# RMS norms of a two-block model: sums of squares, roots and inverses as columns over tokens

## The chip, the cores and the metric

The kernel runs on one core of a Trainium2 chip. The metric is the device time of one execution in microseconds. A core has five engines with queues of their own, which meet through semaphores: TensorE (PE in the profile; its weight loads are PEld), VectorE (DVE), ScalarE (ACT), GpSimd (POOL) and SyncE (SP, which issues the DMAs). TensorE's clock is granted at one of two levels, 1.2 or 2.4 GHz; the profile writes them as 0.50 and 1.00.

## What is computed

Two transformer blocks over 512 tokens of width 1024, in float32. The norms that the change touches are all of this form:

```python
def _rmsnorm(x, g):
    xf = x.astype(jnp.float32)
    y = xf * lax.rsqrt(jnp.mean(xf * xf, axis=-1, keepdims=True) + EPS)
    return (y * g.astype(jnp.float32)).astype(x.dtype)

h = _rmsnorm(x, g_mix[l])                      # "mix": 512 tokens, then h @ w_in
kv = _rmsnorm(mem, g_mem[l]) @ w_mem_kv[l]     # "mem": 256 tokens
x = x + mixed @ w_out[l]
u = _rmsnorm(x, g_mlp[l]) @ w_ff1[l]           # "mlp": 512 tokens
x = x + jnp.square(jax.nn.relu(u)) @ w_ff2[l]

hc = ada_norm(xc, norm1_g[l], sh1c, sc1c)      # "ctx": 256 tokens of context
hx = ada_norm(x, norm1_g[l], sh1, sc1)         # "tokens": 512, ahead of the four mixers
x = x + g2 * conv_ffn(ada_norm(x, norm2_g[l], sh2, sc2), p)   # "ffn": 512
return rmsnorm(x, final_norm_g)                # "final": 512
```

Around them stand stick-breaking attention, an mLSTM and cross-attention in the first block, and pooling, Fourier, Hyena and neighbourhood mixers in the second. Seven norms in all go through one class.

## The kernel before

**Layout.** Activations lie transposed in SBUF: features on the 128 partitions in 8 tiles (`KT`), tokens along the free axis (512, or 256 for mem and ctx). [...]

**Weights.** They are streamed in chunks of 128x1024 into four slots. SP fetches a chunk (L204), ACT rounds it to a high part (`split_high`, L220), POOL subtracts to get the low part (`split_low`, L225), and PE multiplies: three products of 512 columns for each of the 8 tiles, high by high, low by high and high by low. `tile_unit` (L245 to L247) does one chunk, `group_unit` (L263 to L265) does four chunks tile by tile, so that it can begin as soon as the first tile of the normed activations is there.

**A norm** is an object of the class `Norm` with one step for each engine. `square` (ACT, L296) squares one of the 8 tiles into one of two buffers (four at tokens). `add` (PE, L304) multiplies a 128x128 matrix of ones by the squares and accumulates over the 8 tiles, so that a bank of PSUM holds each token's sum on all 128 partitions; in float32 a product runs in two passes. `root` (ACT) loads the table for the root (L308) and takes it over the whole 128 x n (L311). `invert` (DVE, L317) takes the reciprocal of 128 x n in place. `scale` (DVE, L323) multiplies a tile by gain and inverse; `high` (ACT, L329 or L331) and `low` (DVE, L338 or L340) split the result, and PE waits for the low part of tile k.

**What sets the order.** Every engine's program is written out by hand, stage by stage, and each engine runs its queue in that order. At the start, ACT squares the eight tiles, takes the root, splits three chunks, makes the first high tile and splits the fourth. In the cross-attention stage (`x_in_pe`) the loop over four heads `h` has two weight tiles each, then a group of small products for a modulation vector (`mod_units`, L376; `mod_turn`, L390), then at h=1 and h=2 four adds of mem each, then the sums of the query norms (L905, products of one column). In `out_pe` the first four weight tiles are one group; behind it stand four adds of ctx, one of mlp, four of ctx and two of mlp in a row, then weight tile 4, and then one mlp add behind each tile. At tokens and final the first four adds stand together between two dense weight tiles in the middle of the stage, and the other four at its end; at ffn three stand early and one at the end.

Of the kernel before, what the change touches and what calls it, by code (L numbers as in the profile page):

```python
# [10 lines left out]
P = 128  # L11
# [109 lines left out]
def program(nc, t):  # L121
# [8 lines left out]
    def signal(name, step=1):  # L130
# [24 lines left out]
    loads = ["consts", "cols", "x0", "x1", "x2", "x3", "mem", "x_again", "ctx", "feats", "filt_w1", "filt_w2", "filt_w3", "window",  # L155
             "counts0", "counts1", "pool_w", "cs64", "hide", "bias"]
    got = {name: signal(f"in_{name}", 16) for name in loads}
    stored = [signal(f"out_done{i}", 16) for i in range(4)]
# [91 lines left out]
    def group_unit(q, names, hi, lo, ready, cols=S):  # L250

        e, held = q.e, [begin(*name) for name in names]
        order = [(k, i) for k in range(2) for i in range(3)] + [(0, 3), (1, 3)] + [(k, i) for k in range(2, KT - 2) for i in range(4)]
        order += [(k, i) for i in range(4) for k in range(KT - 2, KT)]
        for k, i in order:
            b, (wh, wl), w = slot_bank(*names[i]), held[i], slice(k * P, (k + 1) * P)
            out = bank[b][:, 0:cols]
            q.wait_ge(*ready(k))
            if k == 0:
                q.wait_ge(*lo_made.at(*names[i]))  # L260
                q.wait_ge(*emptied(b))
                fill(b, *names[i])
            e.matmul(out, wh[:, w], hi[:, k, 0:cols], start=(k == 0), stop=False)  # L263
            e.matmul(out, wh[:, w], lo[:, k, 0:cols], start=False, stop=False)  # L264
            last = e.matmul(out, wl[:, w], hi[:, k, 0:cols], start=False, stop=(k == KT - 1))  # L265
            if k == KT - 1:
                last.then_inc(*used.up(*names[i]))
# [16 lines left out]
        i.then_inc(*used.up(*name))  # L284


    class Norm:
        def __init__(self, name, src, n, at, bufs=2, sums=7):
            self.name, self.src, self.n, self.bank, self.bufs = name, src, n, sums, bufs
            self.sq = [place(f"{name}_sq{i}", at + i * n / 256, [P, n]) for i in range(bufs)]  # L290
            self.r = place(f"{name}_r", at + bufs * n / 256, [P, n])

        def square(self, q, k):
            if k >= self.bufs:
                q.wait_ge(*norm_pe.at(self.name, k - self.bufs))
            q.e.activation(self.sq[k % self.bufs][:], self.src[:, k, 0:self.n], ACT.Square).then_inc(*norm_act.up(self.name, "sq", k))  # L296

        def add(self, q, k):
            q.wait_ge(*set_dve.at("ones"))
            q.wait_ge(*norm_act.at(self.name, "sq", k))  # L300
            if k == 0:
                q.wait_ge(*emptied(self.bank))
                fill(self.bank, self.name, "sum")
            q.e.matmul(bank[self.bank][:, 0:self.n], ones[:], self.sq[k % self.bufs][:], start=(k == 0),  # L304
                       stop=(k == KT - 1)).then_inc(*norm_pe.up(self.name, k))

        def root(self, q):
            q.e.preload_act_table(ACT.Sqrt)  # L308
            q.wait_ge(*set_dve.at("eps"))
            q.wait_ge(*norm_pe.at(self.name, KT - 1))  # L310
            q.e.activation(self.r[:], bank[self.bank][:, 0:self.n], ACT.Sqrt, bias=epsc, scale=1.0 / D).then_inc(*norm_act.up(self.name, "root"))  # L311
            take(norm_act, self.name, "sum")

        def invert(self, q):
            q.wait_ge(*got["cols"].at("in"))
            q.wait_ge(*norm_act.at(self.name, "root"))
            q.e.reciprocal(self.r[:], self.r[:]).then_inc(*norm_dve.up(self.name, "r"))  # L317

        def scale(self, q, k, gain):
            q.wait_ge(*norm_dve.at(self.name, "r"))  # L320
            if k >= self.bufs:
                q.wait_ge(*norm_dve.at(self.name, "lo", k - self.bufs))
            q.e.scalar_tensor_tensor(self.sq[k % self.bufs][:], self.src[:, k, 0:self.n], gain, self.r[:], ALU.mult,  # L323
                                     ALU.mult).then_inc(*norm_dve.up(self.name, "scaled", k))

        def high(self, q, k, hi, shift=None):
            q.wait_ge(*norm_dve.at(self.name, "scaled", k))
# [97 lines left out]
    def start_pe(q):  # L425
        for k in range(KT):
            norm_mix.add(q, k)
        group_unit(q, [("sbq", i) for i in range(4)], hhi, hlo, norm_mix.tile)
        for name in [("sbq", i) for i in range(4, KT)] + [("sbk", i) for i in range(KT)]:
            tile_unit(q, name, slot_bank(*name), hhi, hlo)  # L430
        for half in range(2):
            for n in range(4):
                rows_unit(q, ("sbv", half, n), 0, TT, hhi, hlo, 2 * n, 512)

    def start_act(q):
        for k in range(KT):
# [654 lines left out]
    norm_ctx, norm_mlp = Norm("ctx", ctx, M, 160, sums=6), Norm("mlp", resid, S, 172)  # L1091
# [26 lines left out]
    def out_act(q):  # L1118
# [21 lines left out]
        for b in range(2):  # L1140
# [2 lines left out]
            take(ctx_act, "ctxk", b)  # L1143
            split_high(q)
        split_high(q)
        q.wait_ge(*used.at("ctxv", 1))
        for tt in range(MT):
            q.e.activation(vctx[:, tt, :], bank[2 + tt][:, 0:MIX], ACT.Copy).then_inc(*ctx_act.up("v", tt))
# [33 lines left out]
    norm_tokens = Norm("tokens", resid, S, 182, bufs=4, sums=3)  # L1182

    def down_unit(q, name, n, nk, b0, hi, lo):

# [68 lines left out]
    def mlp_dve(q):  # L1254
        e = q.e
        for half in range(2):
            for u in range(HALF):
                i, p = HALF * half + u, u % 2
                q.wait_ge(*norm_dve.at("mlp", "r"))
# [3 lines left out]
                e.scalar_tensor_tensor(fr[p][:], bank[ff1_bank(i)][:], 0.0, norm_mlp.r[:], ALU.max, ALU.mult).then_inc(*u_dve.up("relu", i))  # L1263
# [784 lines left out]
    def ffn_dve(q):  # L2048
# [31 lines left out]
                take(v_dve, "down", g, "down", o)  # L2080
        norm_final.invert(q)
        for k in range(KT):
            q.wait_ge(*norm_dve.at("final", "r"))
            q.wait_ge(*used.at("down", 1, FFN_TILES // 2 - 1))
            e.scalar_tensor_tensor(result[:, k, :], resid[:, k, :], col("final_g", k), norm_final.r[:], ALU.mult, ALU.mult).then_inc(*out_dve.up("out", k))


    def tensor_program(q):
# [75 lines left out]
    def sync_program(q):  # L2164
        for i in range(4):
            fetch(q, f"x{i}", x0[:, 2 * i:2 * i + 2, :], t["xT"][:, 2 * i:2 * i + 2, :])
        fetch(q, "cols", cols[:], t["cols"])
        load_chunks(q, SLOTS)
        fetch(q, "consts", consts[:], t["consts"])
# [273 lines left out]
```

## Time and profile before

| | us |
|---|---|
| median of 3 runs | 2377.77 |
| lowest and highest run | 2377.45, 2378.32 |
| profiled execution, its own time | 2374.24 |
| its span, first to last instruction | 2372.5 |
| PE busy in it | 2233.7 |
| DVE, ACT, POOL busy in it | 775.1, 855.2, 877.7 |

The mean granted TensorE clock of the profiled execution is 0.972 of full speed. A span of an engine is busy time of its own instructions; PE's weight loads are a group by themselves and overlap its products. In the timelines below, equal instructions that follow each other are merged into one row with a count.

### The profile page before, as it was taken

The page shows a single profiled execution, that of the slowest core. Times are in us where ns is not written, and L with a number is a line of the kernel's source. Part 1 is how long each engine was busy: PE and PEld are TensorE (multiplying, and loading weights), DVE is VectorE, ACT ScalarE, POOL GpSimd, SP SyncE. Part 2 cuts the span into 40 slices and gives each one's busy share as a digit, 9 for nine tenths or more (in the row PEclk, how much of TensorE's full clock was granted, in tenths as well). Part 3 has the DMA queues.
Part 4 walks back from the last instruction along what each step waited for, and adds up shares of the span by engine and source line. Part 5 has one row for each costly group of instructions (what it writes and reads, how often), then busy time and mean ns, then how long its engine had stood idle before and what let it go on. Part 6 is the DMA issues. An engine that isn't in the chain of part 4 may idle for free.

```text
span 2372.5 us, 24298 instructions
## 1 busy us (share of the span) xinstructions
PE 2233.7 (94%) x10224; PEld 1789.4 (75%) x10224; DVE 775.1 (33%) x1108; ACT 855.2 (36%) x1248; POOL 877.7 (37%) x364
## 2 busy tenths in 40 slices
PE   6999999999998999999999979977799998999997
PEld 4877778877786777788888857766588876788886
DVE  3001112943312335421021056355622323633201
ACT  4235553435423434433133232343322223333321
POOL 3431224442232615344444422422244442444442
PEclk8999999999898999999999989999899999999999
DMA  4322232231523422433323212311133322333331
GB/s 147 102 68 107 88 112 94 89 89 71 172 104 124 133 90 98 151 111 103 98 89 100 78 66 94 121 63 54 59 102 98 98 90 62 98 97 98 98 98 45
DMA packets 61987, 228.75 MB, mean 96 GB/s; under 512 B 6996, under 2 KB 7380, under 8 KB 61366
## 3 DMA queue, kind: packets, MB, share of 16 engines
q1 hardware_dynamic: 61878, 227.19, 29.4%
q8 instruction: 81, 1.33, 0.2%
q14 instruction: 28, 0.23, 0.0%
HBM read 225.07 MB, written 2.10 MB: 96 GB/s over the span
## 4 chain that ended last, share of the span: by engine, by line
PE 85%; DVE 9%; ACT 4%; issue 1%; DMA 1%; POOL 0%; DVEq 0%; ACTq 0%
PE bank L245 15%; PE bank L246 15%; PE bank L247 15%; PE bank L1198 4%; PE bank L1197 4%; PE bank L1196 4%; DVE ml_acc L694 2%; PE bank L263 2%; PE bank L264 2%; PE bank L265 2%; PE bank L281 2%; PE bank L283 2%; PE bank L282 2%; PE bank L304 2%; PE bank L485 1%
## 5 line engine op out<-in xcount | busy, mean ns | idle before, releaser
L225 POOL TENSOR_TENSOR wlo<-raw,whi 128x1024 fp32r<-128x1024 f32 x360 | 877.5, 2443 | 1460.3 <-ACT whi L220 1460.2
L245 PE MATMUL bank<-hhi,whi 128*128 128x512 f32 x1440 | 569.4, 395 | 2.8 <-DVE gu L2072 2.0
L246 PE MATMUL bank<-hlo,whi 128*128 128x512 f32 x1440 | 563.4, 391 | 0.0
L247 PE MATMUL bank<-hhi,wlo 128*128 128x512 f32 x1440 | 563.3, 391 | 0.0
L220 ACT ACTIVATE whi<-raw 128x1024 fp32r<-128x1024 f32 x360 | 378.1, 1054 | 482.5 <-PE bank L1198 205.4
L245 PEld LDWEIGHTS bank<-hhi,whi 128*128 128x128 f32 x1440 | 272.4, 189 | 63.7 <-issue 6.2
L246 PEld LDWEIGHTS bank<-hlo,whi 128*128 128x128 f32 x1440 | 272.3, 189 | 57.4 <-issue 1.5
L247 PEld LDWEIGHTS bank<-hhi,wlo 128*128 128x128 f32 x1440 | 272.1, 189 | 57.2
L1196 PE MATMUL bank<-ff_uhi,whi 128*128 128x512 f32 x256 | 100.0, 391 | 0.0
L1197 PE MATMUL bank<-ff_ulo,whi 128*128 128x512 f32 x256 | 99.6, 389 | 0.0
L1198 PE MATMUL bank<-ff_uhi,wlo 128*128 128x512 f32 x256 | 99.6, 389 | 0.0
L263 PE MATMUL bank<-hhi,whi 128*128 128x512 f32 x128 | 53.4, 417 | 27.3 <-DVE hlo L340 13.1
L534 DVE SCALAR_TENSOR_TENSOR sb_sp<-bank,sb_tmp 128x512 f32<-128x512 f32 (+3 forms) x32 | 13.5, 483 | 172.6 <-ACT sb_tmp L509 172.6
L1196 PE MATMUL bank<-ffn_hi,whi 128*128 128x512 f32 x176 | 68.9, 391 | 0.0
L1197 PE MATMUL bank<-ffn_lo,whi 128*128 128x512 f32 x176 | 68.5, 389 | 0.0
L1198 PE MATMUL bank<-ffn_hi,wlo 128*128 128x512 f32 x176 | 68.5, 389 | 0.0
L1271 DVE TENSOR_TENSOR resid<-bank,resid 128x512 f32<-128x512 f32 x16 | 11.1, 692 | 162.4 <-PE bank L1198 162.4
L1991 DVE SCALAR_TENSOR_TENSOR resid<-bank,mod,resid 128x512 f32<-128x512 f32 x16 | 12.0, 751 | 155.9 <-PE bank L1198 115.8
L281 PE MATMUL bank<-whi,hhi 128*128 128x512 f32 (+1 forms) x160 | 59.2, 370 | 2.5 <-ACT ml_pad L644 1.8
L694 DVE SCALAR_TENSOR_TENSOR ml_acc<-ml_pad,cols,ml_acc 128x512 f32<-128x512 f32 x48 | 60.2, 1255 | 1.7
L283 PE MATMUL bank<-wlo,hhi 128*128 128x512 f32 (+1 forms) x160 | 58.9, 368 | 0.0
L282 PE MATMUL bank<-whi,hlo 128*128 128x512 f32 (+1 forms) x160 | 58.9, 368 | 0.0
(455 smaller groups left out, 3458.8 us busy)
## 6 DMA issues: line engine op xcount, KB each, us to landing
raw<-in_stream_dram SPq DMA_DIRECT2D x408, 512.0 KB, 3.6
x<-in_xT_dram SPq DMA_DIRECT2D x4, 512.0 KB, 5.2
resid<-in_xT_dram SPq DMA_DIRECT2D x1, 2048.0 KB, 7.4
out_dram<-result SPq DMA_DIRECT2D x4, 512.0 KB, 2.6
na_bias<-in_rpb_dram SPq DMA_DIRECT2D x1, 1792.0 KB, 7.3
x_mem<-in_memT_dram SPq DMA_DIRECT2D x1, 1024.0 KB, 4.9
ctx<-in_ctxT_dram SPq DMA_DIRECT2D x1, 1024.0 KB, 9.6
consts<-in_consts_dram SPq DMA_DIRECT2D x1, 704.0 KB, 10.7
```

The costliest lines, as they stand in the source:

```text
L220: q.e.activation(whi[c % SLOTS][:], raw[c % SLOTS][:], ACT.Copy).then_inc(*hi_made.up(*NAMES[c]))
L225: q.e.tensor_tensor(wlo[c % SLOTS][:], raw[c % SLOTS][:], whi[c % SLOTS][:].bitcast(F32), ALU.subtract).then_inc(*lo_made.up(*NAMES[c]))
L245: e.matmul(out, wh[:, w], hi[:, k, 0:cols], start=(k == 0), stop=False)
L246: e.matmul(out, wh[:, w], lo[:, k, 0:cols], start=False, stop=False)
L247: i = e.matmul(out, wl[:, w], hi[:, k, 0:cols], start=False, stop=(k == KT - 1))
L281: e.matmul(out, hi[:, k, tok], wh[:, w], start=(k == 0), stop=False)
L282: e.matmul(out, lo[:, k, tok], wh[:, w], start=False, stop=False)
L283: i = e.matmul(out, hi[:, k, tok], wl[:, w], start=False, stop=(k == KT - 1))
L694: e.scalar_tensor_tensor(acc[p][:], pad[p][:, tap:tap + S], col("conv_w", i + 16 * tap), acc[p][:], ALU.mult, ALU.add).then_inc(*ml_dve.up ...
L1196: e.matmul(bank[b][:], wh[:, w], hi[:, k, :], start=(k == 0), stop=False)
L1197: e.matmul(bank[b][:], wh[:, w], lo[:, k, :], start=False, stop=False)
L1198: i = e.matmul(bank[b][:], wl[:, w], hi[:, k, :], start=False, stop=(k == nk - 1))
```

## The change

**Sums.** `add` no longer multiplies ones by the squares. For each group of 128 tokens `tt`, the squares of those tokens are the weights and one column of ones is what is streamed, so the sum of 128 tokens lands as a column over 128 partitions. An add of 512 tokens is four products of one column in place of one of 512.

**Root and inverse.** They work on 128x4 (128x2 at mem and ctx) in place of 128x512 (128x256). The load of the root's table goes from just ahead of the root to just ahead of square 4.

**Spread.** DVE multiplies the identity by each column (`diag`, 128x128 each), and a new step on PE, `spread`, multiplies ones by these diagonals, which puts each token's inverse on all partitions, in a PSUM bank. `scale` reads it there. For mlp, ACT copies it to SBUF (`mlp_r`).

**Order.** At the start ACT splits one chunk ahead of the root and the others later, and PE's first group begins with two tiles of chunk 0, then chunk 1. SP fetches the identity by itself ahead of the other constants.

```diff
     class Norm:
         def square(self, q, k):
             if k >= self.bufs:
                 q.wait_ge(*norm_pe.at(self.name, k - self.bufs))
+            if k == KT // 2:
+                q.e.preload_act_table(ACT.Sqrt)
             q.e.activation(self.sq[k % self.bufs][:], self.src[:, k, 0:self.n], ACT.Square).then_inc(*norm_act.up(self.name, "sq", k))
...
-            q.e.matmul(bank[self.bank][:, 0:self.n], ones[:], self.sq[k % self.bufs][:], start=(k == 0),
-                       stop=(k == KT - 1)).then_inc(*norm_pe.up(self.name, k))
+            for tt in range(self.toks):
+                i = q.e.matmul(bank[self.bank][:, tt:tt + 1], self.sq[k % self.bufs][:, tt * P:(tt + 1) * P], ones[:, 0:1],
+                               start=(k == tt == 0), stop=(k == KT - 1), skip_group_check=True)
+            i.then_inc(*norm_pe.up(self.name, k))
 
         def root(self, q):
-            q.e.preload_act_table(ACT.Sqrt)
             q.wait_ge(*set_dve.at("eps"))
             q.wait_ge(*norm_pe.at(self.name, KT - 1))
-            q.e.activation(self.r[:], bank[self.bank][:, 0:self.n], ACT.Sqrt, bias=epsc, scale=1.0 / D).then_inc(*norm_act.up(self.name, "root"))
+            q.e.activation(self.col[:, 0:self.toks], bank[self.bank][:, 0:self.toks], ACT.Sqrt, bias=epsc, scale=1.0 / D).then_inc(*norm_act.up(self.name, "root"))
...
-            q.e.reciprocal(self.r[:], self.r[:]).then_inc(*norm_dve.up(self.name, "r"))
+            q.e.reciprocal(self.col[:, 0:self.toks], self.col[:, 0:self.toks]).then_inc(*norm_dve.up(self.name, "inverse"))
+            q.wait_ge(*norm_dve.at(self.name, "inverse"))
+            q.wait_ge(*got["ident"].at("in"))
+            for tt in range(self.toks):
+                q.e.tensor_scalar(self.diag[:, tt, :], ident, self.col[:, tt:tt + 1], None, ALU.mult).then_inc(*norm_dve.up(self.name, "diag", tt))
+
+        def spread(self, q):
+            for tt in range(self.toks):
+                q.wait_ge(*norm_dve.at(self.name, "diag", tt))
...
+                i = q.e.matmul(self.r[:, tt * P:(tt + 1) * P], ones[:], self.diag[:, tt, :], start=(tt == 0), stop=True, skip_group_check=True)
+            i.then_inc(*norm_pe.up(self.name, "spread"))
...
     def start_pe(q):
         for k in range(KT):
             norm_mix.add(q, k)
-        group_unit(q, [("sbq", i) for i in range(4)], hhi, hlo, norm_mix.tile)
+        norm_mix.spread(q)
+        group_unit(q, [("sbq", i) for i in range(4)], hhi, hlo, norm_mix.tile, first=GROUP_AT_START)
...
+        split_high(q)
         norm_mix.root(q)
-        split_high(q, LEAD)
+        split_high(q)
         for k in range(KT):
             norm_mix.high(q, k, hhi)
-            if k == 0:
+            if k in (0, 2):
                 split_high(q)
...
+            if h == 3:
+                norm_mem.spread(q)
             q.wait_ge(*x_act.at("q squared", h, 1))
...
+            if i == 4:
+                norm_ctx.spread(q)
             if i:
                 norm_mlp.add(q, i - 1)
         norm_mlp.add(q, KT - 1)
         for b in range(2):
             q.wait_ge(*norm_ctx.tile(KT - 1))
             tile_unit(q, ("ctxk", b), b, chi, clo, cols=M)
+        norm_mlp.spread(q)
...
         filters = filters_pe(q)
+        norm_tokens.spread(q)
...
+        norm_ffn.spread(q)
         group_unit(q, order[:4], hhi, hlo, norm_ffn.tile)
...
         for k in range(4, KT):
             norm_final.add(q, k)
+        norm_final.spread(q)
```

**Where instructions stand.** First PE's queue in `out_pe`, behind the last products of the first group of weight tiles (`L265` before) and ahead of weight tile 4 (`L245` before); `ctx_sq` and `mlp_sq` are the buffers of squares. Before:

```order
L265 MATMUL bank<-mixhi,wlo_58 128x512
L304 MATMUL bank<-ctx_sq_138,ones 128x256
L304 MATMUL bank<-ctx_sq_139,ones 128x256
L304 MATMUL bank<-ctx_sq_138,ones 128x256
L304 MATMUL bank<-ctx_sq_139,ones 128x256
L304 MATMUL bank<-mlp_sq_141,ones 128x512
```

After:

```order
L268 MATMUL bank<-mixhi,wlo_58 128x512
L316 MATMUL bank<-ones,ctx_sq_138 128x1 x2
L316 MATMUL bank<-ones,ctx_sq_139 128x1 x2
L316 MATMUL bank<-ones,ctx_sq_138 128x1 x2
L316 MATMUL bank<-ones,ctx_sq_139 128x1 x2
L316 MATMUL bank<-ones,mlp_sq_141 128x1 x4
```

Each add stays where it stood and is now two or four products of one column; the six adds behind these change in the same way.

Then ACT's queue at h=2 of the cross-attention stage, from the split of a weight chunk (`whi`) to the root of the query norms (`L947` before). Before:

```order
L220 ACTIVATE whi_56<-raw_52 128x1024
L296 ACTIVATE mem_sq_128<-x_mem 128x256
L296 ACTIVATE mem_sq_129<-x_mem 128x256
L296 ACTIVATE mem_sq_128<-x_mem 128x256
L296 ACTIVATE mem_sq_129<-x_mem 128x256
L308 ACT_TABLE_LOAD
L311 ACTIVATE mem_r<-bank,small 128x256
L947 ACTIVATE small<-bank,small 128x4
```

After:

```order
L220 ACTIVATE whi_56<-raw_52 128x1024
L306 ACT_TABLE_LOAD
L307 ACTIVATE mem_sq_128<-x_mem 128x256
L307 ACTIVATE mem_sq_129<-x_mem 128x256
L307 ACTIVATE mem_sq_128<-x_mem 128x256
L307 ACTIVATE mem_sq_129<-x_mem 128x256
L323 ACTIVATE small<-bank,small 128x2
L978 ACTIVATE small<-bank,small 128x4
```

The load of the table has moved ahead of four squares for which PE's adds wait.

Last, DVE's queue at the start of the kernel. Before:

```order
L317 RECIPROCAL mix_r<-mix_r 128x512
L323 SCALAR_TENSOR_TENSOR mix_sq_70<-x_68,cols,mix_r 128x512
L323 SCALAR_TENSOR_TENSOR mix_sq_71<-x_68,cols,mix_r 128x512
L338 TENSOR_TENSOR hlo<-mix_sq_70,hhi 128x512
L323 SCALAR_TENSOR_TENSOR mix_sq_70<-x_68,cols,mix_r 128x512
```

After:

```order
L329 RECIPROCAL small<-small 128x4
L333 TENSOR_SCALAR mix_diag<-consts,small 128x128 x4
L348 SCALAR_TENSOR_TENSOR mix_sq_70<-x_68,cols,bank 128x512
L348 SCALAR_TENSOR_TENSOR mix_sq_71<-x_68,cols,bank 128x512
L365 TENSOR_TENSOR hlo<-mix_sq_70,hhi 128x512
```

The reciprocal is over four columns, four diagonals stand behind it, and the scales read the inverse from a bank.

## Rows read from the trace of the kernel before

**Rows 1.** The page: the engines' busy time, and the chain that ended last.

```profile
PE 2233.7 (94%) x10224; PEld 1789.4 (75%) x10224; DVE 775.1 (33%) x1108; ACT 855.2 (36%) x1248; POOL 877.7 (37%) x364
...
PE 85%; DVE 9%; ACT 4%; issue 1%; DMA 1%; POOL 0%; DVEq 0%; ACTq 0%
```

**Rows 2.** The waits of PE: total us, times, longest.

```profile
PE bank L263 <- DVE hlo L340: 13.1, 2, 6.6
...
PE bank L263 <- DVE x_memlo L338: 7.2, 1, 7.2
...
PE bank L304 <- ACT mem_sq L296: 2.8, 2, 1.4
```

**Rows 3.** Timeline of the start: start, duration, work, count [idle before, releaser].

```profile
5.58 9.21 PE L304 MATMUL bank<-mix_sq,ones 128*128 128x512 f32 x16 [5.58 <-ACT mix_sq L296]
...
15.71 3.35 DVE L317 RECIPROCAL mix_r<-mix_r 128x512 f32<-128x512 f32 x1 [14.69 <-ACT mix_r L311]
16.63 10.16 POOL L225 TENSOR_TENSOR wlo<-raw,whi 128x1024 fp32r<-128x1024 f32 x4 [16.19 <-ACT whi L220]
...
27.39 0.80 PE L263 MATMUL bank<-hhi,whi 128*128 128x512 f32 x1 [12.61 <-DVE hlo L338]
```

**Rows 4.** Timeline of mem at h=2.

```profile
730.53 2.34 PE L304 MATMUL bank<-mem_sq,ones 128*128 128x256 f32 x8 [1.42 <-ACT mem_sq L296]
...
732.13 1.28 ACT L308 ACT_TABLE_LOAD   x1
732.70 1.84 PE L905 MATMUL bank<-ones,x_sq 128*128 128x1 f32 x16
733.43 0.47 ACT L311 ACTIVATE mem_r<-bank,small 128x256 f32<-128x256 f32 x1
...
736.02 0.99 PE L390 MATMUL bank<-cols,mod_row_x 128*128 128x2 f32 x4 [1.47 <-DVE mod_row_x L384]
```

**Rows 5.** Windows, PE: length, busy (instructions), granted clock, DMA share, GB/s.

```profile
712.70:716.90 4.20, 4.13 (x28) 1.00 1.00 398
717.00:722.00 5.00, 5.00 (x24) 1.00 0.16 62
732.70:736.00 3.30, 1.85 (x17) 1.00 0.84 329
736.10:742.90 6.80, 6.80 (x18) 0.50 0.00 1
1575.80:1579.10 3.30, 1.54 (x6) 1.00 0.00 0
```

**Rows 6.** Timeline of ctx in `out_pe`: its two groups of four adds.

```profile
967.89 2.34 PE L304 MATMUL bank<-ctx_sq,ones 128*128 128x256 f32 x8 [1.29 <-ACT ctx_sq L296]
...
971.27 2.33 PE L304 MATMUL bank<-ctx_sq,ones 128*128 128x256 f32 x8 [0.19 <-ACT ctx_sq L296]
```

**Rows 7.** Timeline: four passes of two columns at half clock.

```profile
636.16 1.01 PE L390 MATMUL bank<-cols,mod_row 128*128 128x2 f32 x4 [0.59 <-DVE mod_row L384]
```

**Rows 8.** Timeline of tokens, from the second four adds to the first group.

```profile
1367.81 3.59 PE L304 MATMUL bank<-tokens_sq,ones 128*128 128x512 f32 x8
...
1371.44 0.69 ACT L311 ACTIVATE tokens_r<-bank,small 128x512 f32<-128x512 f32 x1 [0.78 <-PE bank L304]
...
1373.15 2.34 POOL L225 TENSOR_TENSOR wlo<-raw,whi 128x1024 fp32r<-128x1024 f32 x1 [6.98 <-ACT whi L220]
...
1377.90 0.80 PE L263 MATMUL bank<-hhi,whi 128*128 128x512 f32 x1 [6.50 <-DVE hlo L340]
```

**Rows 9.** Timeline of ffn's first product and of final's reciprocal.

```profile
1986.23 0.79 PE L263 MATMUL bank<-hhi,whi 128*128 128x512 f32 x1 [6.59 <-DVE hlo L340]
...
2360.52 3.35 DVE L317 RECIPROCAL final_r<-final_r 128x512 f32<-128x512 f32 x1 [3.40 <-ACT final_r L311]
```

**Rows 10.** Lines of small operations: count, ns min/median/max, first and last start.

```profile
L947 ACT ACTIVATE small<-bank,small x4: 247/264/265, 699.0 to 756.4; 128x4 f32<-128x4 f32 x4
...
L1074 DVE RECIPROCAL small<-small x4: 179/180/180, 821.0 to 886.1; 128x4 f32<-128x4 f32 x4
...
L1077 DVE TENSOR_SCALAR x_p<-x_p,small x16: 348/350/2503, 821.3 to 887.1; 128x256 f32<-128x256 f32 x16
```

More of the change, by code:

```diff
@@ L154, in program @@
     out_dve = signal("out_dve")
-    loads = ["consts", "cols", "x0", "x1", "x2", "x3", "mem", "x_again", "ctx", "feats", "filt_w1", "filt_w2", "filt_w3", "window",
+    loads = ["ident", "consts", "cols", "x0", "x1", "x2", "x3", "mem", "x_again", "ctx", "feats", "filt_w1", "filt_w2", "filt_w3", "window",
              "counts0", "counts1", "pool_w", "cs64", "hide", "bias"]
@@ L248, in tile_unit, with group_unit @@
         i.then_inc(*used.up(*name))
-    def group_unit(q, names, hi, lo, ready, cols=S):
+    GROUP_FIRST = [(k, i) for k in range(2) for i in range(3)] + [(0, 3), (1, 3)]
+    GROUP_AT_START = [(0, 0), (1, 0), (0, 1), (1, 1), (2, 0), (2, 1), (0, 2), (1, 2), (2, 2), (3, 0), (3, 1), (3, 2), (0, 3), (1, 3), (2, 3), (3, 3)]
+    def group_unit(q, names, hi, lo, ready, cols=S, first=GROUP_FIRST):
         e, held = q.e, [begin(*name) for name in names]
-        order = [(k, i) for k in range(2) for i in range(3)] + [(0, 3), (1, 3)] + [(k, i) for k in range(2, KT - 2) for i in range(4)]
+        order = first + [(k, i) for k in range(len(first) // 4, KT - 2) for i in range(4)]
         order += [(k, i) for i in range(4) for k in range(KT - 2, KT)]
@@ L284, in rows_unit, with __init__ @@
         i.then_inc(*used.up(*name))
+    NORM_COLS = {"mix": 164, "mem": 168, "ctx": 172, "mlp": 176, "tokens": 180, "ffn": 232, "final": 236}
     class Norm:
-        def __init__(self, name, src, n, at, bufs=2, sums=7):
-            self.name, self.src, self.n, self.bank, self.bufs = name, src, n, sums, bufs
+        def __init__(self, name, src, n, at, bufs=2, sums=7, spread=7):
+            self.name, self.src, self.n, self.bank, self.bufs, self.to, self.toks = name, src, n, sums, bufs, spread, n // P
             self.sq = [place(f"{name}_sq{i}", at + i * n / 256, [P, n]) for i in range(bufs)]
-            self.r = place(f"{name}_r", at + bufs * n / 256, [P, n])
+            self.diag = place(f"{name}_diag", at + bufs * n / 256, [P, n // P, P])
+            self.r = bank[spread][:, 0:n]
+            self.col = small[:, NORM_COLS[name]:NORM_COLS[name] + TT]
         def square(self, q, k):
@@ L316, in invert @@
             q.wait_ge(*norm_act.at(self.name, "root"))
-            q.e.reciprocal(self.r[:], self.r[:]).then_inc(*norm_dve.up(self.name, "r"))
+            q.e.reciprocal(self.col[:, 0:self.toks], self.col[:, 0:self.toks]).then_inc(*norm_dve.up(self.name, "inverse"))
[6 more added lines that the diff above has]
+                q.wait_ge(*norm_dve.at(self.name, "diag", tt))
+                if tt == 0:
+                    q.wait_ge(*emptied(self.to))
+                    fill(self.to, self.name, "r")
+                i = q.e.matmul(self.r[:, tt * P:(tt + 1) * P], ones[:], self.diag[:, tt, :], start=(tt == 0), stop=True, skip_group_check=True)
+            i.then_inc(*norm_pe.up(self.name, "spread"))
         def scale(self, q, k, gain):
-            q.wait_ge(*norm_dve.at(self.name, "r"))
+            q.wait_ge(*norm_pe.at(self.name, "spread"))
             if k >= self.bufs:
                 q.wait_ge(*norm_dve.at(self.name, "lo", k - self.bufs))
-            q.e.scalar_tensor_tensor(self.sq[k % self.bufs][:], self.src[:, k, 0:self.n], gain, self.r[:], ALU.mult,
+            q.e.scalar_tensor_tensor(self.sq[k % self.bufs][:], self.src[:, k, 0:self.n], gain, self.r, ALU.mult,
                                      ALU.mult).then_inc(*norm_dve.up(self.name, "scaled", k))
+            if k == KT - 1:
+                take(norm_dve, self.name, "r")
         def high(self, q, k, hi, shift=None):
@@ L1090, in program @@
     kctx, vctx = place("kctx", 198.25, [P, 2, M]), place("vctx", 200.25, [P, MT, MIX])
-    norm_ctx, norm_mlp = Norm("ctx", ctx, M, 160, sums=6), Norm("mlp", resid, S, 172)
+    norm_ctx, norm_mlp = Norm("ctx", ctx, M, 160, sums=6, spread=6), Norm("mlp", resid, S, 172)
+    mlp_r = place("mlp_r", 178, [P, S])
     def out_pe(q):
@@ L1145, in out_act @@
         split_high(q)
+        q.wait_ge(*norm_pe.at("mlp", "spread"))
+        q.e.activation(mlp_r[:], norm_mlp.r, ACT.Copy).then_inc(*norm_act.up("mlp", "r"))
+        take(norm_act, "mlp", "r")
         q.wait_ge(*used.at("ctxv", 1))
@@ L1181, in program @@
     ft = [place(f"ff_t{i}", 172 + 2 * i, [P, S]) for i in range(2)]
-    norm_tokens = Norm("tokens", resid, S, 182, bufs=4, sums=3)
+    norm_tokens = Norm("tokens", resid, S, 182, bufs=4, sums=3, spread=4)
     def down_unit(q, name, n, nk, b0, hi, lo):
@@ L1258, in mlp_dve @@
                 i, p = HALF * half + u, u % 2
-                q.wait_ge(*norm_dve.at("mlp", "r"))
+                q.wait_ge(*norm_act.at("mlp", "r"))
                 q.wait_ge(*used.at("ff1", i))
@@ L1262, in mlp_dve @@
                     q.wait_ge(*u_act.at("square", i - 2))
-                e.scalar_tensor_tensor(fr[p][:], bank[ff1_bank(i)][:], 0.0, norm_mlp.r[:], ALU.max, ALU.mult).then_inc(*u_dve.up("relu", i))
+                e.scalar_tensor_tensor(fr[p][:], bank[ff1_bank(i)][:], 0.0, mlp_r[:], ALU.max, ALU.mult).then_inc(*u_dve.up("relu", i))
                 take(u_dve, "ff1", i)
@@ L2082, in ffn_dve @@
         for k in range(KT):
-            q.wait_ge(*norm_dve.at("final", "r"))
+            q.wait_ge(*norm_pe.at("final", "spread"))
             q.wait_ge(*used.at("down", 1, FFN_TILES // 2 - 1))
-            e.scalar_tensor_tensor(result[:, k, :], resid[:, k, :], col("final_g", k), norm_final.r[:], ALU.mult, ALU.mult).then_inc(*out_dve.up("out", k))
+            e.scalar_tensor_tensor(result[:, k, :], resid[:, k, :], col("final_g", k), norm_final.r, ALU.mult, ALU.mult).then_inc(*out_dve.up("out", k))
     def tensor_program(q):
@@ L2166, in sync_program @@
             fetch(q, f"x{i}", x0[:, 2 * i:2 * i + 2, :], t["xT"][:, 2 * i:2 * i + 2, :])
+        fetch(q, "ident", consts[:, 0, :], t["consts"][:, 0, :])
         fetch(q, "cols", cols[:], t["cols"])
         load_chunks(q, SLOTS)
-        fetch(q, "consts", consts[:], t["consts"])
+        fetch(q, "consts", consts[:, 1:len(CONSTS), :], t["consts"][:, 1:len(CONSTS), :])
         load_through(q, "ml_proj", KT - 1)
```

## Prediction, made before the changed kernel ran

> **What bounds the kernel now.** I read the page first: PE is busy for 94% of the span and holds 85% of the chain that ended last [rows 1]. So a norm costs time only where PE waits for it, where its own products stand in PE's queue, or where it changes TensorE's clock. The waits of PE give the first [rows 2]: 13.1 us in two gaps (tokens, ffn) for the first `hlo` tile, 2.8 us for `mem_sq`; the start has one of 12.61 [rows 3]. The timelines show what fills a gap: after the adds come root (0.69), reciprocal of 128x512 (3.35), scale, high, low [rows 3, 8]. The windows show the third way, and I think it decides: at 732.70 PE ran 16 one-column products and one other in 1.85 of 3.30 us, and its next 6.80 us, solid with 512-column products, ran at granted clock 0.50, that is 1.2 instead of 2.4 GHz [rows 5]. At 1575.80 PE was busy for even less of a stretch as long (1.54 us), but with products of 512 and 256 columns, and the clock stood at 1.00 [rows 5]. One-column products keep PE busy, but they seem not to hold its clock.
>
> **Products of the sums.** Before, an add of 512 tokens is two passes of 512 columns, 8 of them in 3.59 us, so about 0.43 each and 0.86 an add [rows 8]. After, it is four products of one column, 8 passes. Such passes exist: 16 in 1.84 us at full clock, 0.115 each, so 0.92 an add [rows 4]; at half clock four passes of a like kind take 1.01 us, about 0.21 each beside the tail of the last, so 1.71 an add [rows 7]. The work is the same at full clock and double at half clock, since the 128 columns of weights now are the work. What is lost is 512 streamed columns per pass.
>
> **Price of a fall.** The 6.80 us of half-rate products after 732.70 would be 3.4 at full rate [rows 5]: a fall costs 3.4 us when dense work follows.
>
> **Start.** Adds began at 5.58 and took 9.21; the clock rose inside them [rows 3]. With one column it stays low: 8 x 1.71 = 13.7, so sums are ready near 19.3, 4.5 later. Then root on four columns 0.26, reciprocal 0.18 [rows 10], four diagonals, last spread product at half clock 0.43 (two passes at twice 0.107, the 128-column share of the 512-column pass), handoffs 0.4. A diagonal of 128x128 I put at 0.2, between 0.18 for 4 columns and 0.35 for 256 [rows 10], four at 0.8. Together 2.1 in place of root and reciprocal with 4.04 [rows 3, 8]. So `r` comes near 21.4, 2.3 late. PE's 27.39 was late for another cause: DVE's scales and lows stood beside POOL's four products from 16.63 to 26.79 [rows 3]. Scale now reads `r` from PSUM and chunk 0 alone comes first, so the first product may start near 24.7, but the second k tile's low meets POOL's next product and PE stands until about 27.8. Taken: -0.6, with -3 and +3 as ends.
>
> **Mem, h=1 and h=2.** At h=1 the stretch from 712.70 held 4.13 of 4.20 us of PE work, half of it the dense adds, and the clock stayed 1.00 after it [rows 5]. After the change all of it is one-column products: I expect a fall, +3.4. At h=2 the clock falls already. There the table load of 1.28 moves from behind square 7 to ahead of square 4 [rows 4]; PE waits 1.42 for that square, so it is on the path: +1.3. Cold adds cost +1.3 (16 passes x 0.1, less some under squares). Against it, PE's later wait of 1.47 for `mod_row_x`, which stood in DVE's queue behind the reciprocal of 128x256, goes: -1.5 [rows 4]. Net +1.1. Mem's spread at h=3 lies ahead of a wait of 7.2 us for `x_memlo` [rows 2], whose high half stands in ACT's queue behind splits of chunks still on their way: nothing; without that cover it is 0.43.
>
> **Ctx and mlp.** The table load again goes ahead of square 4 of ctx, where PE waited only 0.19 [rows 6]: 1.28, of which about 0.5 runs under slower products, +0.8. Two ctx groups and three mlp adds become 56 passes; I take 32 of them at half clock, 3.3 more, and the dense tile behind them falls with them, +3.4. Together +7.5 (ends 1 and 10). The two spreads are new on PE with nothing to hide them: 4 and 8 passes x 0.107 = 0.43 + 0.86, +1.3. Mlp's root and reciprocal were off PE's path and stay so; its copy on ACT too.
>
> **Tokens, ffn, final, first halves.** Four adds (ffn three) stand in a row between dense tiles, about 3.4 us. If that makes the clock fall it costs 3.4; dense work stands on both sides, so I take half: +1.7, +1.3, +1.7.
>
> **Tokens, ffn, final, gaps.** Before, PE stood 6.50 and 6.59 [rows 8, 9]. Root and reciprocal, 4.04, become 2.1: -2.0. But POOL's product starts 1.02 after root's end (1373.15 against 1372.13) [rows 8], and the last diagonal ends about there. One tensor_scalar that started beside a POOL product took 2.503 in place of 0.35 [rows 10]. Between -2.0 and +0.3 I take -1.3 at tokens, and +0.3 for its second four adds at 0.92 against 0.86: -1.0. At ffn one add is left and 0.1 of table load goes: -1.5. At the end, where the reciprocal's 3.35 is bare [rows 9] and no POOL product stands: -2.0 + 0.3 for adds: -1.6, rounded for a cold spread.
>
> **Sum.** -0.6 + 3.4 + 1.1 + 7.5 + 1.3 + (1.7 + 1.3 + 1.7) + (-1.0 - 1.5 - 1.6) = +13.3 us. On the profiled execution's 2374.24 this is 2387.5; that execution lies 0.15% under the median of the three, so on their footing 2377.8 + 13.3 = **2391**, slower by 0.56%.
>
> **A page that prices the table higher.** The load takes 1.28 and root starts 0.02 behind it [rows 4]. The Trainium skill, "ScalarE: Activation LUTs", What ACT_TABLE_LOAD costs, gives about 2.7 us with a drain; the trace here does not show the drain. By it, mem and ctx would pay 1.4 more each, near 2394.
>
> **Rivals.**
> (1) One-column products hold the clock, as a busy PE would. Then adds cost 0.92 everywhere, and the short chain counts in full: start -5 (sums at 14.8 as before, `r` 2 us sooner, table load gone from the path, one whole POOL product less ahead of the first low), ctx with the table in front +1.6, mem -0.7, spreads +1.3, tokens -1.8, ffn -2.2, final -2.1: -9, near **2369**, faster. For it: 732.70 also has an idle 1.47, so the fall there may be the idling's. Against it: 1575.80, where PE idled more and nothing fell [rows 5]. It decides once a run of adds that is solid on PE is followed by clock 1.00. The Trainium skill, "TensorE: Matmul & The Clock Gate", What's actually happening, has the clock set by how busy PE has been; read for PE's busy time, that is this rival. 0.12.
> (2) The clock falls only where PE also idles (start, mem, ctx) and not in the first halves: 13.3 - 4.7 = +8.6, near **2386**. 0.22.
> (3) Diagonals fall behind POOL's product at start, tokens and ffn, each 2.3 dearer than I took off, near +7 together: **2398**. Point of decision: the last diagonal starting after POOL. 0.13.
> (4) The move hardly costs: ctx falls for a shorter stretch, and first halves don't: +3 or less, **2380**. 0.08.
>
> **How the numbers follow.** My forecast has 0.45, (1) 0.12, (2) 0.22, (3) 0.13, (4) 0.08. About 0.2% (4.8 us) is what a measurement of this kernel tells from no change: 2373.0 to 2382.5. Faster is (1), 0.12; same is (4) and the low edge of (2), 0.11; slower the rest, 0.77. The range leaves out (1) and the far side of (3), some 0.18: 2379 to 2400.
>
> **What would show it.** PEclk after the adds at 717, 975 and 33 us: 0.50 there bears me out, 1.00 is rival (1). At ctx PE should wait about 1 us for `ctx_sq` 4 behind the table load. The gaps at tokens and ffn should be 4.5 to 5.3 us; near 7 is rival (3). Mean granted clock should fall from 0.972 to about 0.965. The sum is wrong if the start lies over 3 us from 27.4, since that is its least certain place.

## The result, and the profile after

The changed kernel takes 2389.0 us (median of 5 runs, 2387.26 to 2390.43). Before, it took 2377.45 us beside it (5 runs). The ratio is 1.0056, with a 95% interval of 1.0044 to 1.0067: slower by 0.56%. The prediction was 2391. The profiled execution took 2390.43 us with a span of 2388.7, at a mean granted clock of 0.968 against 0.972.

The two profiled executions are 16.2 us apart, more than the medians (11.55). Executions of one kernel spread over 3 to 7 us in these comparisons, and these two lie near opposite ends: after's is the slowest of its five, before's is close to the fastest of its own. So what I read below, term by term, sums to 16.2, and a part of it is difference between executions. Over the later comparisons the kernel before had medians of 2374.3 to 2374.95, which would make the change worth about 14 us.

The page of after, the engines' busy time and the chain that ended last [rows 1]:

```profile
PE 2266.7 (95%) x10544; PEld 1844.1 (77%) x10544; DVE 761.3 (32%) x1132; ACT 853.1 (36%) x1249; POOL 876.2 (37%) x364
...
PE 85%; DVE 8%; ACT 4%; issue 1%; DMA 1%; POOL 0%; DVEq 0%; SPq 0%; ACTq 0%
```

PE is busy for 33 us more than before, in a span 16 us longer. DVE lost 14 us of busy time: its reciprocals are 19 us shorter, and the 24 new diagonals take 7 of that back. So the waits got shorter by 17 us and the work on PE longer by 33. The waits of PE show the first part [rows 2]:

```profile
PE bank L266 <- DVE hlo L367: 4.8, 2, 2.4
PE bank L266 <- DVE x_memlo L365: 4.5, 2, 4.3
...
PE bank L316 <- ACT mem_sq L307: 4.3, 2, 2.8
PE bank L266 <- DVE hlo L365: 3.8, 2, 2.2
...
PE bank L316 <- ACT ctx_sq L307: 3.0, 2, 1.7
```

The two gaps of tokens and ffn fell from 13.1 us to 4.8, plus about 0.9 each for the first diagonal ahead of the spread. The waits for `mem_sq` and `ctx_sq` grew (longest 1.4 to 2.8, and 1.3 to 1.7), since the table now loads ahead of square 4. The second part is in the windows of PE (length, busy with its instructions, granted clock, DMA share, GB/s), at mem h=1, at ctx and at tokens:

```profile
713.00:719.10 6.10, 6.03 (x36) 0.68 0.84 281
719.20:721.80 2.60, 2.60 (x7) 0.50 0.21 84
...
975.40:982.30 6.90, 6.90 (x33) 0.50 0.19 68
982.30:988.00 5.70, 5.70 (x15) 0.50 0.00 0
...
1345.20:1348.90 3.70, 3.70 (x35) 1.00 0.29 117
1349.00:1353.60 4.60, 4.60 (x14) 0.63 0.33 114
```

The last two rows are the plainest. From 1345.20 PE ran the first four adds of tokens without a hole, 3.70 of 3.70 us, and then dense 512-column products; those ran with the clock at 0.50 for most of the next 4.60 us. Nothing was waited for there. The same adds in the kernel before, with 512 columns, and the stretch behind them:

```profile
1331.70:1335.30 3.60, 3.60 (x10) 1.00 0.30 113
1335.40:1339.00 3.60, 3.60 (x17) 1.00 0.42 147
```

At mem h=1 the picture is the same: before, 717.00 onward stood at 1.00 [rows 5]. So it is at ctx, where the second adds and the tile behind them ran at 1.00 before:

```profile
971.20:974.70 3.50, 3.35 (x11) 1.00 0.57 176
974.80:980.00 5.20, 5.20 (x24) 1.00 0.00 0
```

At the start, after:

```profile
5.43 6.96 PE L316 MATMUL bank<-ones,mix_sq 128*128 128x1 f32 x32 [5.43 <-ACT mix_sq L307]
...
12.75 6.99 PE L316 MATMUL bank<-ones,mix_sq 128*128 128x1 f32 x32 [0.35 <-ACT mix_sq L307]
...
20.42 0.88 DVE L333 TENSOR_SCALAR mix_diag<-consts,small 128x128 f32<-128x128 f32 x4
20.76 2.08 PE L341 MATMUL bank<-mix_diag,ones 128*128 128x128 f32 x8 [1.03 <-DVE mix_diag L333]
...
25.07 0.80 PE L266 MATMUL bank<-hhi,whi 128*128 128x512 f32 x1 [2.23 <-DVE hlo L365]
...
25.78 2.44 DVE L365 TENSOR_TENSOR hlo<-mix_sq,hhi 128x512 fp32r<-128x512 f32 x1
...
28.28 0.79 PE L266 MATMUL bank<-hhi,whi 128*128 128x512 f32 x1 [1.57 <-DVE hlo L365]
```

The 64 passes of the adds end at 19.74 (before, 14.79 [rows 3]). The first product still starts 2.3 us sooner than 27.39 [rows 3], and the second tile stops 1.57 us for a low part that took 2.44 beside POOL's product. In all, 0.56 us is won.

### The profile page after: what moved, and what is told of

Its sections match the earlier page's. It is cut to its first block, busy times and chain, and to the rows that moved or that the text cites. A ratio compares the mean times of both kernels' runs of the same rounds, so it can differ in the third digit from the quotient of the medians.

```text
span 2388.7 us, 24972 instructions
## 1 busy us (share of the span) xinstructions
PE 2266.7 (95%) x10544; PEld 1844.1 (77%) x10544; DVE 761.3 (32%) x1132; ACT 853.1 (36%) x1249; POOL 876.2 (37%) x364
## 4 chain that ended last, share of the span: by engine, by line
PE 85%; DVE 8%; ACT 4%; issue 1%; DMA 1%; POOL 0%; DVEq 0%; SPq 0%; ACTq 0%
PE bank L245 15%; PE bank L247 15%; PE bank L246 15%; PE bank L1234 4%; PE bank L1235 4%; PE bank L1236 4%; DVE ml_acc L723 2%; PE bank L266 2%; PE bank L316 2%; PE bank L268 2%; PE bank L267 2%; PE bank L284 2%; PE bank L286 2%; PE bank L285 2%; PE bank L514 1%
## 5 line engine op out<-in xcount | busy, mean ns | idle before, releaser
L245 PE MATMUL bank<-hhi,whi 128*128 128x512 f32 x1440 | 569.4, 395 | 2.8 <-DVE gu L2113 2.0
L245 PEld LDWEIGHTS bank<-hhi,whi 128*128 128x128 f32 x1440 | 272.5, 189 | 63.5 <-issue 6.2
```

## The experiments

Each kernel ran 5 rounds beside the kernel before, on the same chip. A time "against" another is the difference of medians. The comparisons are four: the changed kernel in the first, E1 to E4, E5 to E10, and E11 with E12. The kernel before had 2377.45 us in the first and 2374.3 to 2374.95 in the others, so a difference of 3 us or less between kernels of different comparisons is not clear by the times alone; where I use one, I name what the traces show.

**E1: more columns, nothing else.** The adds stream 128 columns of ones in place of one. Weights, number of products and waits are the changed kernel's.

```diff
-                i = q.e.matmul(bank[self.bank][:, tt:tt + 1], self.sq[k % self.bufs][:, tt * P:(tt + 1) * P], ones[:, 0:1],
+                i = q.e.matmul(bank[self.bank][:, tt * P:tt * P + 128], self.sq[k % self.bufs][:, tt * P:(tt + 1) * P], ones[:, 0:128],
...
-            q.e.activation(self.col[:, 0:self.toks], bank[self.bank][:, 0:self.toks], ACT.Sqrt, bias=epsc, scale=1.0 / D).then_inc(*norm_act.up(self.name, "root"))
+            q.e.activation(self.col[:, 0:self.toks], bank[self.bank][:, 0:self.n:P], ACT.Sqrt, bias=epsc, scale=1.0 / D).then_inc(*norm_act.up(self.name, "root"))
```

> The changed kernel with one difference: each product of an add streams 128 columns of ones in place of one, so that a token group's sums fill 128 equal columns and root reads every 128th. Count of products, weights and waits stay. My theory (one-column products do not hold TensorE's clock): the falls behind the adds at mem h=1, ctx, tokens, ffn and final go, the clock rises inside the adds at the start, and the time falls by 10 to 18 us, to 2371 to 2379. Rival (the clock falls for PE's waits and for the table load in front of the squares, not for the columns): the granted clock behind the adds stays 0.50 and the time stays within 3 us of 2389.

Measured: 2370.87 us, 18 us below the changed kernel and 4 below the kernel before (ratio 0.9976, 0.9964 to 0.9987), at a mean granted clock of 0.975 against 0.968. The windows of E1 at the first four adds of tokens:

```profile
1337.50:1341.30 3.80, 3.80 (x33) 1.00 0.38 130
1341.40:1345.00 3.60, 3.60 (x19) 1.00 0.52 146
```

It is the pair of 1345.20 and 1349.00 above: PE solid in both kernels, the same products, the same 32 loads of weights, and the clock behind them 1.00 where it was 0.63. Behind the first adds of ffn and final the fall is gone too. At mem and ctx I expected the same, and there it is not so. The windows of E1 behind mem h=1, behind mem h=2, and at ctx (second adds, tile behind them):

```profile
717.00:722.00 5.00, 5.00 (x17) 0.66 0.26 101
739.10:745.10 6.00, 6.00 (x17) 0.50 0.00 0
973.80:977.20 3.40, 3.40 (x17) 0.50 0.08 28
978.20:983.50 5.30, 5.30 (x25) 1.00 0.00 0
```

Half clock lasts 3.4 us at mem h=1 in place of 6.8, and 3.4 at ctx in place of 13.7, but 10.2 at mem h=2 in both kernels. So the rival, that waits or the table made the clock fall, is out at tokens, ffn and final, where PE waits for 0.4 us or not at all. At mem h=2 and ctx PE still waits 2.85 and 1.53 us for the square behind the table, and there the waits may have a part in what is left; E2, E10 and E12 say more. With weights that change at every pass, as here, the extra columns cost little: 32 passes took 3.73 us against 3.63, 16 of mem 2.38 against 2.17.

**E2: the table back at the root.** All seven norms.

```diff
-            if k == KT // 2:
+            if k == KT // 2 and self.name not in ('mix', 'mem', 'ctx', 'mlp', 'tokens', 'ffn', 'final'):
                 q.e.preload_act_table(ACT.Sqrt)
...
         def root(self, q):
+            if self.name in ('mix', 'mem', 'ctx', 'mlp', 'tokens', 'ffn', 'final'):
+                q.e.preload_act_table(ACT.Sqrt)
```

> The changed kernel with the load of the root's table back where it was, just ahead of the root, in all seven norms. My theory: PE's wait for square 4 falls by 1.3 us at mem h=2 and at ctx, the clock falls as before, and the time is 1.5 to 3 us lower, near 2386.5 (at mem a later idle may give part of it back). Rival (the earlier load is hidden, or its gain at the start, ffn and final is worth more): within 1 us of 2389, or above it.

Measured: 2385.08 us, 3.9 below the changed kernel, so the direction is mine and the size a little more; as distances to the kernel before beside each (10.1 and 11.6) it is only 1.4. At mem h=2 PE's wait for square 4 is 1.42 again instead of 2.84, and at ctx the second group of adds starts with no wait:

```profile
733.65 2.55 PE L316 MATMUL bank<-ones,mem_sq 128*128 128x1 f32 x16 [1.42 <-ACT mem_sq L307]
...
971.42 3.57 PE L316 MATMUL bank<-ones,ctx_sq 128*128 128x1 f32 x16
```

The second row's 16 passes still run at half clock, though PE no longer waits ahead of them: the columns, and not the wait, for the clock stands at 0.50 for 13.6 us there, as long as in the changed kernel. Between the two traces the load's old place gains 1.4 us at mem, 1.4 at ctx, and 0.5 at the start, where the moved load also stood ahead of a square that PE waited for.

**E3: mem, ctx and mlp as before.** In these three ones times squares, the table just ahead of the root, the wide root and reciprocal, no spread and no copy; the other four as changed.

> The changed kernel with mem, ctx and mlp computed as before the change (ones by squares of 256 or 512 columns, table, root and reciprocal over the whole width, no spread), and mix, tokens, ffn and final as changed. My theory: nearly the whole loss sits in these three (offset between the two traces +13 us from 711 to 1020), so 2376 to 2379. Rival (falls at tokens, ffn and final cost as much as these three): 2382 or more.

Measured: 2377.63 us, 11.4 below the changed kernel (ratio to before 1.0006, 0.9997 to 1.0015). Three norms held nearly the whole loss, and the other four together come out even.

**E4: both.** E3 with 128 streamed columns in mix, tokens, ffn and final.

> As the kernel before at mem, ctx and mlp; mix, tokens, ffn and final as changed, but with 128 columns streamed in each product of an add. My theory: the clock holds as in the kernel before, and the short chain shows at the start (-3 to -6), tokens, ffn (-2 each) and the end (-2): 2365 to 2370, faster than both kernels. Rival (the gap that root and reciprocal leave is filled by POOL's products or loads, so that shortening them gains nothing): 2375 to 2379.

Measured: 2366.53 us, ratio 0.9954 (0.9942 to 0.9967). So the short chain of root, inverse and spread is worth about 8 us in the four norms where PE waits for it, and in E3 one-column products took all of that away. At the start E4 showed my rival (3) at work; the sums were ready earlier, and the diagonals met POOL:

```profile
16.78 4.64 POOL L225 TENSOR_TENSOR wlo<-raw,whi 128x1024 fp32r<-128x1024 f32 x2 [16.34 <-ACT whi L220]
17.50 0.18 DVE L344 RECIPROCAL small<-small 128x4 f32<-128x4 f32 x1 [16.46 <-ACT small L335]
17.71 4.19 DVE L348 TENSOR_SCALAR mix_diag<-consts,small 128x128 f32<-128x128 f32 x4
```

Four diagonals took 4.19 us in place of 0.88, while the reciprocal beside the same product took its 0.18. The Trainium skill, "SBUF — State Buffer", Who interferes with whom, tells of a pair of ports that VectorE and GpSimd share; these rows agree with it.

**E5: the start in its old order,** with all else as changed.

```diff
-        group_unit(q, [("sbq", i) for i in range(4)], hhi, hlo, norm_mix.tile, first=GROUP_AT_START)
+        group_unit(q, [("sbq", i) for i in range(4)], hhi, hlo, norm_mix.tile)
...
-        split_high(q)
         norm_mix.root(q)
-        split_high(q)
+        split_high(q, LEAD)
         for k in range(KT):
             norm_mix.high(q, k, hhi)
-            if k in (0, 2):
+            if k == 0:
                 split_high(q)
```

> The changed kernel with the start's order as before the change: PE's group takes tile 0 of three chunks first, ACT takes the root ahead of all splits, then three splits, and the fourth behind the first high tile. Sums, root, inverse, spread as changed. My theory (the new order keeps POOL's products away from the first tiles, and that is what offsets the slow adds): the first group gets going 3 to 5 us later, 2392 to 2394. Rival (the order is worth nothing, since the second tile's low part meets POOL's product in either order): within 1 us of 2389.

Measured: 2388.73 us, the same as the changed kernel. My theory of the order fell. The first product starts 1.2 us later (26.23), but three chunks are ready for the first tile, so PE has work until the second low part is done, and from 27.68 on the old order is 0.6 us ahead.

**E7: POOL out of the way at the start.** E4 with the splits of chunks 0 and 1 ahead of the root.

```diff
             norm_mix.square(q, k)
-        split_high(q)
+            if k in (3, 5):
+                split_high(q)
         norm_mix.root(q)
-        split_high(q)
         for k in range(KT):
             norm_mix.high(q, k, hhi)
-            if k in (0, 2):
+            if k in (1, 3):
                 split_high(q)
```

> Against the kernel with mem, ctx and mlp as before and 128 streamed columns elsewhere (2366.5): only ACT's order at the start differs; chunks 0 and 1 are split behind squares 3 and 5, ahead of the root, and chunks 2 and 3 behind the high tiles 1 and 3. There the diagonals took 4.19 us in place of 0.88, beside POOL's products from 16.78 to 21.42, and the second low tile 2.44. My theory (POOL's products block the diagonals and the low tiles): the products end ahead of the root, the first group starts 3 to 4 us earlier and does not stop at its second tile, 2361 to 2364. Rival (chunk 0 has not landed by square 3, and ACT then stands with squares behind it): 2366 to 2370.

Measured: 2365.26 us (2360.51 to 2366.88), 1.3 below E4, less than I expected and within the spread of the runs. The start did what it should: diagonals at 0.88 again, second tile at 25.03 in place of 28.65, and by 29 us the profiled execution was 5.2 us ahead of E4's. It lost 3.2 us of that from 697 on, and some more in other stages: behind the query norms of head 0, whose products have one column and are in no way touched, the clock fell in E7 and not in E4. Windows of E7, then of E4, behind the same products:

```profile
697.80:704.00 6.20, 6.20 (x18) 0.57 0.50 188
```

```profile
698.80:704.00 5.20, 5.20 (x24) 1.00 0.75 288
```

What comes before these stretches is the same work in both kernels, at another moment of the execution. I can't say from these runs what makes it fall in the one and not in the other.

**E9: mlp alone as before,** on E1.

> The changed kernel with 128 streamed columns (2370.9) and only mlp computed as before (512-column products, root and reciprocal over the whole width, no spread on PE, no copy on ACT). My theory: mlp's spread of 0.9 us and its copy (PE's wait for `vctx` 2.06 in place of 1.6) lie on the path, and a stretch at clock 0.50 behind them costs 1.6 more: 2368 to 2369. Rival (only the spread counts): 2370.

Measured: 2368.74 us, 2.1 below E1. That is not clear by the times alone, but behind mlp's spread and copy E1's trace falls 2.8 us further behind E9's, and the half clock behind `vctx` (1021.6 to 1025.0 in E1) is not in E9. Mlp's adds cost the same in both kernels, so this is the price of its spread and of the copy behind it.

**E10: mem short as well,** on E7: columns, 128 streamed, the table just ahead of the root.

> As the kernel with the early splits, but mem too with columns, 128 streamed columns, its table loaded just ahead of the root. What differs is PE's wait at h=2 for `mod_row_x`, 1.47 us behind the reciprocal of 128x256. Theory (that wait goes, and the spread at h=3 is covered by the wait for the first `x_memlo`): 1 to 1.5 us below the kernel with the early splits. Rival (the time comes back in the wait for `x_memlo`): no difference.

Measured: 2358.61 us, 6.7 below E7, far more than the wait. In the traces 1.2 us of it is the wait for `mod_row_x` (1.47 to 0.23), and 3.1 is the stretch at 697, which stands at 1.00 in E10. The rest arises in stages that the edit does not touch. So the sum is no measure of this edit.

**E11: the disputed mechanism where the change is not.** The kernel before, with the 16 passes of the query norms (L905 [rows 4]) streaming 128 columns.

```diff
-                    i = q.e.matmul(bank[5][:, tt:tt + 1], xsq[h % 2][:, k, tt * P:(tt + 1) * P], ones[:, 0:1], start=(k == 0), stop=(k == 1))
+                    i = q.e.matmul(bank[5][:, tt * P:(tt + 1) * P], xsq[h % 2][:, k, tt * P:(tt + 1) * P], ones[:], start=(k == 0), stop=(k == 1))
...
-            e.activation(small[:, 68 + 4 * h:72 + 4 * h], bank[5][:, 0:TT], ACT.Sqrt, bias=epsc, scale=1.0 / X_HD).then_inc(*x_act.up("q roots", h))
+            e.activation(small[:, 68 + 4 * h:72 + 4 * h], bank[5][:, 0:512:P], ACT.Sqrt, bias=epsc, scale=1.0 / X_HD).then_inc(*x_act.up("q roots", h))
```

> The kernel before the change with one difference in a place that the change does not touch: the 16 products for the query norms of each head (L905, the row at 732.70) stream 128 columns of ones in place of one, and the root behind them reads every 128th. PE's wait of 1.47 for `mod_row_x` at h=2 stays. My theory (the fall behind 732.70 is the one-column products'): the stretch behind it keeps clock 1.00, and the time is 2 to 4 us below that of the kernel before. Rival (the fall is the wait's): the stretch stays at 0.50, and the time is within 1 us of before.

Measured: 2370.73 us against 2374.3 for the kernel before, ratio 0.9983 (0.9974 to 0.9992). Up to 736 us the two traces are never half a microsecond apart; E11's timeline, then its windows there:

```profile
732.55 1.95 PE L905 MATMUL bank<-ones,x_sq 128*128 128x128 f32 x16
...
735.87 0.61 PE L390 MATMUL bank<-cols,mod_row_x 128*128 128x2 f32 x4 [1.37 <-DVE mod_row_x L384]
```

```profile
732.00:735.40 3.40, 2.50 (x20) 1.00 0.99 382
735.50:742.30 6.80, 6.43 (x30) 1.00 0.02 10
```

PE waits 1.37 us, as before, and the stretch that stood at 0.50 [rows 5] stands at 1.00. From 736.33 to 739.62 the offset to before grows from -0.5 to -3.3 us.

**E12: the same edit on E10.**

> The same difference in the fastest kernel so far (mem with columns, early splits; 2358.6). My theory: some of the heads' stretches ran at 0.50 by chance of where they fall, and those go; 0 to 3 us below it, 2355.5 to 2358.6, and closer runs. Rival (128 columns cost PE more than one): above 2359.

Measured: 2357.46 us, ratio 0.9928 (0.9915 to 0.9942), the fastest version: columns with 128 streamed in mix, mem, tokens, ffn, final and the query norms, ctx and mlp as before, mem's table at the root, chunks 0 and 1 split ahead of the root. The gain over E10 (1.2 us) is within the spread of the runs. The traces show more than the times. Behind the query norms of mem h=1 and h=2, E10, then E12:

```profile
713.80:719.00 5.20, 5.20 (x17) 0.67 0.31 111
733.70:740.00 6.30, 6.30 (x22) 0.73 0.04 16
```

```profile
714.40:719.00 4.60, 4.60 (x21) 1.00 0.29 116
732.70:740.00 7.30, 7.30 (x34) 1.00 0.05 17
```

PE waits 1.42 us for a square of mem in both, so at these two places the one-column query norms made the difference, and the wait of 1.42 alone brought no fall. At mem h=2 the 10.2 us of half clock in E1, with the wait of 2.85, had become 3.4 in E10, with 1.42; so the table's wait seems to have had a part there. The 6.8 us of half clock that E12 saves here came back at places that the edit does not touch (as at 487 and 1535 us): the mean granted clock of both profiled executions is 0.979.

## Why the prediction was right, step by step

I matched the same products of PE in the two profiled traces and read how far after lies behind before. The terms of the sum beside that:

| step | forecast, us | read, us |
|---|---|---|
| start | -0.6 | -0.6 |
| mem, h=1 | +3.4 | +3.1 |
| mem, h=2 | +1.1 | +1.3 |
| wait ahead of mem's keys | 0 | -2.8 |
| adds of ctx and mlp, tile behind | +7.5 | +7.1 |
| spreads of ctx and mlp | +1.3 | +1.6 |
| mlp's copy, and a stretch at 0.50 behind it | 0 | +2.1 |
| first halves: tokens, ffn, final | +1.7, +1.3, +1.7 | +1.7, +3.2, +1.7 |
| gaps: tokens, ffn, final | -1.0, -1.5, -1.6 | +0.1, -2.5, -1.2 |
| stages that the change does not touch | 0 | +1.4 |
| sum | +13.3 | +16.1 |

The time agrees with the forecast better than its terms do; misses on both sides cancel in part, and that is luck.

**The clock** carried the sum, and E1 and E11 show the step: behind runs of one-column products the clock fell, and behind the same runs with 128 columns, at tokens, ffn, final and the query norms of h=2, it did not. The price was right as well: the fall that I had put at 3.4 us took 3.3 with it when E11 removed it. My evidence for it had been the pair of rows at 732.70 and 1575.80 [rows 5], with an idle wait in the first that could have been the cause; E11, which keeps a wait of 1.37, takes that doubt away. It is not the whole of it: at mem h=2 and ctx the waits for the table seem to have had a part (E1, E10), and one-column query norms also stood in stretches where nothing fell (697 and 715 in the kernel before). Rival (1) is out: 3.70 us of solid one-column products were followed by 0.63. The Trainium skill, "TensorE: Matmul & The Clock Gate", What's actually happening, has the clock follow how busy PE has been; the 3.70 of 3.70 us at 1345.20 speaks against reading that as PE's busy time.

**Half a chance, three times taken.** I took half of 3.4 us for each run of four adds between dense tiles. At tokens and final the full fall did not come, but a shorter one (1.5 and 1.3 us lost); at ffn more (1.9). Rival (2), no fall there, is out. That the halves came out near my number was luck: I had meant either all or nothing.

**The table ahead of square 4** was on PE's path as said. I had counted 1.3 at mem and 0.8 at ctx; PE's waits grew by 1.42 and 1.55 (from 0.19 to 1.74), and the trace of E2 gives 1.4 back at each and 0.5 at the start. The mechanism was right and its size too small. The tile behind ctx made up for it: it lost 2.5 us where I had put 3.4. The Trainium skill, "ScalarE: Activation LUTs", What ACT_TABLE_LOAD costs, has 1.28 us for the load and about 2.66 with a drain; the loads here took 1.28, and the squares behind them started within 0.02, so the trace agrees on the load and shows no drain.

**Mlp** is the step that failed. I wrote that its root and reciprocal were off PE's path "and stay so; its copy on ACT too". The copy was not: it stands in ACT's queue ahead of `vctx`, for which PE waits.

```profile
1027.06 0.58 ACT L1182 ACTIVATE mlp_r<-bank 128x512 f32<-128x512 f32 x1
...
1027.53 0.65 ACT L1186 ACTIVATE vctx<-bank 128x256 f32<-128x256 f32 x2
1028.05 0.47 PE L266 MATMUL bank<-hhi,whi 128*128 128x512 f32 x1 [2.06 <-ACT vctx L1186]
```

PE waited 2.06 us there (1.6 before), and the next tiles ran at half clock for a while, 1.6 us more. E9, without spread and copy, gives 2.1 us back by the medians, the spread's part included.

**Mem's give-back.** Of the 4.4 us lost at mem, 2.8 came back in the wait ahead of the keys' group: 4.3 us in place of 7.2 [rows 2]. But in E11 and E3, whose mem norm is the kernel before's, that wait is 5.0 and 4.5 us, and in no trace but that of before is it over 5.0. So I leave open whether the change has a part in it.

**The gaps** shrank as worked out. From the last add's end to the first product tokens now takes about 5.3 us, with the diagonals at 0.87, done as POOL's product began. Its gap gained the 1.0 I took, and the tiles behind it then stayed at half clock longer (5.7 us against 3.3), which gave the gain back. Rival (3), diagonals behind POOL, did not come about in the changed kernel: at the start its slow adds let POOL's first product finish (at 20.36, the diagonals from 20.42), and at tokens the diagonals were done as POOL's product began. In E4 they did, at the start, for 3.3 us where I had put 2.3.

**The start** was right in its size and right about the second tile's low part; the credit that I gave to the new order was wrong, as E5 shows.

## What to carry to other kernels

Ahead of replacing streamed columns by weight loads, look at what TensorE does next: small products that keep the engine busy can still cost the clock of the dense tiles behind them. Where the weights change with every pass, try streaming the width that costs little (here 128 columns in 3.73 us in place of one in 3.63): it kept the clock at most of the places here. Shorten a chain only where the bounding engine waits for its end: of seven norms four had such a wait, ctx and mlp only paid for the extra steps, and mem won 1.2 us at one small wait, once its table was back at the root and its adds streamed 128 columns (E10). When a load or a copy is moved ahead on a queue, every instruction behind it is late by as much, and one of them may be what the bounding engine waits for.

## What the runs showed that I had not expected

A stretch of unchanged work can change clock because of its moment: behind the query norms of head 0, E7 ran at 0.57 and E4 at 1.00. It is worth some 3 us, more than several of the edits, and the spread of the runs goes with the clock too (E7: 2360.5 us at a mean of 0.979, 2366.9 at 0.975). And a tensor_scalar from a constant in SBUF can be held for as long as a POOL product lasts (four diagonals 4.19 us in E4, 0.88 free), while a reciprocal of four columns beside the same product took its 0.18.
